# Gates and head norms of a recurrent unit as 64 by 64 products in quarters of the TensorE array

**Profiler page.** How to read it: one execution, slowest core, us unless ns; L and a number is a source line. 1 busy time by engine, 2 the same in 40 slices (tenths; PEclk the granted TensorE clock), 3 DMA queues, 4 the chain that set the end, 5 groups by cost and what they waited for, 6 DMA issues and landing times.

```text
span 974.5 us, 16049 instructions; the slowest of 8 cores (971.5 to 974.5 us)
## 1 busy us (share of the span) xinstructions
PE 953.3 (98%) x4468; PEld 436.0 (45%) x4468; DVE 757.3 (78%) x772; ACT 761.0 (78%) x1053; POOL 149.5 (15%) x279
## 2 busy tenths in 40 slices
PE   5899999999999999999999999999999999999997
PEld 3444444444444444444444444444444444444443
DVE  4599999997887787787788787778777777777644
ACT  6699999998887877887878877877877878877522
POOL 2222222221111111111111111111100000100000
PEclk9999999999999999999999999999999999999999
DMA  8987777786445566445566445555334454230342
GB/s 213 152 143 150 135 130 135 134 148 142 102 105 116 107 135 135 106 103 112 109 140 132 104 102 118 109 119 106 71 74 87 108 109 92 70 79 23 129 154 106
DMA packets 47462, 113.14 MB, mean 116 GB/s; under 512 B 28177, under 2 KB 28305, under 8 KB 43538
## 3 DMA queue, kind: packets, MB, share of 16 engines
q0 software_dynamic: 7344, 54.79, 34.1%
q1 hardware_dynamic: 39314, 56.90, 19.8%
q10 hardware_dynamic: 720, 0.43, 0.2%
HBM read 143.83 MB, written 16.78 MB: 165 GB/s over the span
## 4 chain that ended last, share of the span: by engine, by line
PE 94%; DMA 2%; ACT 1%; issue 1%; DVE 1%; SPq 0%; POOL 0%; ACTq 0%; DVEq 0%; POOLq 0%
PE ps L417 66%; PE ps L494 22%; PE ps L452 3%; DMA Y<-x 2%; PE ps L463 1%; PE ps L458 1%; DVE cB L891 0%; SPq L229 0%; ACT junk L604 0%; DVE cB L897 0%; PE ps L430 0%; POOL sti L312 0%; DVE cA L877 0%; ACT cY L694 0%; ACT l L688 0%
## 5 line engine op out<-in xcount | busy, mean ns | idle before, releaser
L417 PE MATMUL ps<-xnT,wbuf 128*128 128x512 bf16 x3056 | 677.7, 379 | 0.9 <-ACT l L635 0.5
L417 PEld LDWEIGHTS ps<-xnT,wbuf 128*128 128x128 bf16 x3056 | 298.9, 98 | 361.6 <-issue 3.1
L494 PE MATMUL ps<-wout,Y 128*128 128x512 bf16 x1024 | 229.0, 379 | 0.0
L494 PEld LDWEIGHTS ps<-wout,Y 128*128 128x128 bf16 x1024 | 100.1, 98 | 120.9 <-issue 0.6
L862 DVE SCALAR_TENSOR_TENSOR l<-l,PAR,l 128x1024 f32<-128x1024 f32 x96 | 123.0, 1281 | 11.5 <-ACT l L635 5.0
L988 DVE TENSOR_TENSOR xr<-ps,xr 128x512 f32<-128x512 f32 x56 | 38.5, 690 | 88.5 <-PE ps L494 88.5
L716 ACT ACTIVATE l<-ps,epsb 128x512 f32<-128x512 f32 x64 | 42.1, 697 | 72.1 <-PE ps L463 72.1
L317 POOL TENSOR_TENSOR sto<-sto,mhalf 128x1 f32<-128x1 f32 x31 | 32.5, 1049 | 360.9 <-DVE sto L960 360.9
L891 DVE SCALAR_TENSOR_TENSOR cB<-cA,PAR,cB 128x1024 f32<-128x1024 f32 x64 | 82.1, 1282 | 6.7 <-POOL cA L339 3.0
L942 DVE TENSOR_TENSOR_SCAN l<-l,HS 128x1024 f32<-128x1024 f32 x32 | 75.2, 2351 | 7.2 <-DVE l L934 7.2
L928 DVE SCALAR_TENSOR_TENSOR l<-l,l 128x1024 f32<-128x1024 f32 x32 | 39.1, 1223 | 39.3 <-ACT l L670 39.3
(11 more groups left out here) (86 smaller groups left out, 1029.4 us busy)
## 6 DMA issues: line engine op xcount, KB each, us to landing
wbuf<-w_in_r POOLq DMA_DIRECT2D x30, 1536.0 KB, 14.5
xin<-x SPq DMA_DIRECT2D x28, 512.0 KB, 4.4
xr<-x SPq DMA_DIRECT2D x28, 512.0 KB, 14.2
out<-xr SPq DMA_DIRECT2D x27, 512.0 KB, 2.7
Y<-x SPq DMA_DIRECT2D x8, 512.0 KB, 10.4
wout<-w_out_r POOLq DMA_DIRECT2D x8, 512.0 KB, 15.5
wbuf<-w_in_r POOLq DMA_DIRECT2D x12, 256.0 KB, 12.6
out<-xin SPq DMA_DIRECT2D x4, 512.0 KB, 2.7
```

The source lines that it names most:

```text
L417: last = h.matmul(b, lhsT=wbuf[s][:, kk, k, :], rhs=xnT[m % 2][:, k, half(i)], start=(k == 0), stop=(k == NK - 1))
L494: last = h.matmul(bank[b], lhsT=y_block(m, t, c), rhs=wout[:, c, half(i)], start=(c == 0), stop=(c == 15))
```

**Old kernel.**

| what | value |
| --- | --- |
| median of 3 runs | 975.45 us (974.35 to 976.32) |
| the profiled execution | 975.56 us, span of its slowest core 974.5 us |
| granted TensorE clock, all cores | 0.998 to 1.0 of full speed |
| busy: PE, DVE, ACT, POOL | 953.3, 757.3, 761.0, 149.5 us |
| chain that ended last | PE 94%, DMA 2%, ACT 1%, issue 1%, DVE 1% |
| gate products (L452) | 128 of 379 ns, no idle time before them |
| head norm sums of the recurrent part (L463) | 64 of 379 ns, no idle time before them |
| ScalarE's logarithm of the head norm (L716) | 72.1 us idle before it, ended by PE L463 |
| first projections of X (L430) | 4.4 us idle before them, 2.7 of it ended by the DMA of `wbuf` |
| spreading the gate weights (L1019), two copies | 0.8 us, 419 ns each |

**Task.**

```python
def rg_lru_mixer(x_in, conv_w, conv_b, w_a, b_a, w_i, b_i, lam):
    u = causal_depthwise_conv(x_in, conv_w) + conv_b
    uh = u.reshape(bsz, s, N_LRU_HEADS, LRU_HEAD_DIM)          # 16 heads of 64 channels
    r = jax.nn.sigmoid(jnp.einsum('bshd,hde->bshe', uh, w_a).reshape(bsz, s, d) + b_a)
    i = jax.nn.sigmoid(jnp.einsum('bshd,hde->bshe', uh, w_i).reshape(bsz, s, d) + b_i)
    log_a = RG_LRU_C * r * jax.nn.log_sigmoid(lam)
    a = jnp.exp(log_a)
    drive = jnp.sqrt(-jnp.expm1(2.0 * log_a)) * (i * u)
    _, h = lax.associative_scan(_lru_combine, (a, drive), axis=1)
    return h

xn = rms_norm(h, ln_g)                                         # x: (8, 4096, 1024)
proj = jnp.einsum('bsd,de->bse', xn, w_in)                     # six blocks of 1024 columns
y_conv = short_conv_mixer(b_gate, c_gate, x_conv, conv_w)      # b * conv3(c * x)
y_conv = headwise_rms_norm(y_conv, 8, conv_out_g) * jax.nn.silu(g_conv)
y_lru = rg_lru_mixer(x_lru, ...)
y_lru = headwise_rms_norm(y_lru, 16, lru_out_g) * jax.nn.silu(g_lru)
y = jnp.concatenate([y_conv, y_lru], axis=-1)
h = h + jnp.einsum('bse,ed->bsd', y, w_out)
return rms_norm(h, final_g)
```

**Modification.** From unit 9 on, each gate and each sum of squares of the recurrent part is two 64x64 by 64x512 products instead of one 128x128 by 128x512. For the first half of the tokens they use the two diagonal quarters of the array. For the second half the two 64-channel blocks are written to `lUH` exchanged (head 0 in partitions 64 to 127 and the other way round), and the products use the other two quarters, with a second copy of the gate weights, `gwx`. The cast of u and the square of h are therefore three instructions of 512 tokens, two of them over 64 partitions, where they were one of 1,024. At the start, GpSimd issues the casting load of the X weights first and without waiting for a tile of x, the load of the XC weights moves behind tile 3, the loads of `ones` and `blk` move from ScalarE's queue to SyncE's, and the transposes of tile 4 go ahead of the first XC projection.

```diff
+    gwx = sb("gwx", [128, 2, 8, 64], BF16)
...
+    def by_block(u):
+
+        return u >= 9
...
     def sp_program(h):
         h.wait_ge(d_wk[0][KINDS.index("GC")], 16)
+        h.dma_start(out=ones[:], in_=ones_d).then_inc(d_nrm, 16)
+        h.dma_start(out=blk[:], in_=blk_d).then_inc(d_nrm, 16)
...
     def pool_program(h):
         h.memset(one_row, 1.0).then_inc(p_one, 1)
+        cast_kind(h, 0, 0)
...
-        for k, g in enumerate((0, 2, 5, 6, 7)):
+        for k, g in ((1, 3), (2, 5), (3, 6), (4, 7)):
             h.wait_ge(d_x0[g], 16)
             cast_kind(h, 0, k)
...
     def gate(h, u, gi, i):
...
         h.wait_ge(v_U, 4 * u + 4)
+        if by_block(u):
+            if i == 1:
+                h.wait_ge(v_gw, 4)
+                h.wait_ge(v_UX, 2 * (u - 8))
+            last = None
+            for two in range(2):
+                chans, rows = slice(two * 64, (two + 1) * 64), slice((two ^ i) * 64, (two ^ i) * 64 + 64)
+                w = gw[rows, gi, u % 8, chans] if i == 0 else gwx[rows, gi, u % 8, :]
+                last = h.matmul(bank[b][chans, :], lhsT=w, rhs=lUH[rows, half(i)], start=True, stop=True)
+            last.then_inc((e_R, e_I)[gi], 1)
+            return
         h.matmul(bank[b], lhsT=gw[:, gi, u % 8, :], rhs=lUH[:, half(i)], start=True, stop=True).then_inc(
...
     def norm_lru(h, u, i):
         b = aux_free(h, "NL", 2 * u + i)
         h.wait_ge(a_H2, u + 1)
-        h.matmul(bank[b], lhsT=blk[:], rhs=lUH[:, half(i)], start=True, stop=True).then_inc(e_NL, 1)
+        if not by_block(u):
+            h.matmul(bank[b], lhsT=blk[:], rhs=lUH[:, half(i)], start=True, stop=True).then_inc(e_NL, 1)
+            return
+        if i == 1:
+            h.wait_ge(a_HX, 2 * (u - 8))
+        last = None
+        for two in range(2):
+            chans, rows = slice(two * 64, (two + 1) * 64), slice((two ^ i) * 64, (two ^ i) * 64 + 64)
+            last = h.matmul(bank[b][chans, :], lhsT=ones[rows, chans], rhs=lUH[rows, half(i)], start=True, stop=True)
+        last.then_inc(e_NL, 1)
...
     def pe_program(h):
             if u == 0:
+                transposes(h, 4)
                 proj(h, u, 1)
-                transposes(h, 4)
...
     def sq_h(h, u):
...
+        h.activation(out=lUH[:, half(0)], in_=l2[u % 2][:, half(0)], func=AF.Square).then_inc(a_H2, 1)
+        for two in range(2):
+            chans, rows = slice(two * 64, (two + 1) * 64), slice((two ^ 1) * 64, (two ^ 1) * 64 + 64)
+            h.activation(out=lUH[rows, half(1)], in_=l2[u % 2][chans, half(1)], func=AF.Square).then_inc(a_HX, 1)
...
     def act_program(h):
-        h.dma_start(out=ones[:], in_=ones_d).then_inc(d_nrm, 16)
-        h.dma_start(out=blk[:], in_=blk_d).then_inc(d_nrm, 16)
...
     def cast_u(h, u):
...
+        h.tensor_copy(out=lUH[:, half(0)], in_=l2[u % 2][:, half(0)]).then_inc(v_U, 1)
+        for two in range(2):
+            chans, rows = slice(two * 64, (two + 1) * 64), slice((two ^ 1) * 64, (two ^ 1) * 64 + 64)
+            h.tensor_copy(out=lUH[rows, half(1)], in_=l2[u % 2][chans, half(1)]).then_inc(v_UX, 1)
...
+    def spread_exchanged(h):
+        for two in range(2):
+            h.tensor_copy(out=gwx[slice((1 - two) * 64, (2 - two) * 64), :, :, :].rearrange("p a c e -> p (a c) e"),
+                          in_=gw_in[two * 64:(two + 1) * 64, :, :]).then_inc(v_gw, 1)
...
     def dve_program(h):
                 spread_gates(h)
                 cast_u(h, u)
+                spread_exchanged(h)
                 mul_c(h, u, 0)
```

More of the change, by code:

```diff
@@ L109, in build_program @@
     e_R, e_I, e_NC, e_NL, e_T, e_O, e_g = (sem("e_" + k) for k in ("R", "I", "NC", "NL", "T", "O", "g"))
-    (a_X, a_U, a_XC, a_SL, a_SC, a_TR, a_TI, a_A, a_A2, a_Y2, a_LM, a_M, a_LC, a_RC, a_H2, a_LL, a_RL, a_SQ, a_par, a_g, a_LI, a_RI, a_XT) = (
+    (a_X, a_U, a_XC, a_SL, a_SC, a_TR, a_TI, a_A, a_A2, a_Y2, a_LM, a_M, a_LC, a_RC, a_H2, a_LL, a_RL, a_SQ, a_par, a_g, a_LI, a_RI, a_XT, a_HX) = (
         sem("a_" + k) for k in ("X", "U", "XC", "SL", "SC", "TR", "TI", "A", "A2", "Y2", "LM", "M", "LC", "RC", "H2", "LL",
-                                "RL", "SQ", "par", "g", "LI", "RI", "XT"))
+                                "RL", "SQ", "par", "g", "LI", "RI", "XT", "HX"))
     a_last, v_last, a_end, v_end, d_end = (sem(k) for k in ("a_last", "v_last", "a_end", "v_end", "d_end"))
-    (v_U, v_CX, v_CV, v_Y, v_YM, v_NC, v_IU, v_DR, v_H, v_HM, v_NL, v_IS, v_XN, v_XT, v_O, v_OS, v_F, v_par, v_gw) = (
-        sem("v_" + k) for k in ("U", "CX", "CV", "Y", "YM", "NC", "IU", "DR", "H", "HM", "NL", "IS", "XN", "XT", "O",
+    (v_U, v_UX, v_CX, v_CV, v_Y, v_YM, v_NC, v_IU, v_DR, v_H, v_HM, v_NL, v_IS, v_XN, v_XT, v_O, v_OS, v_F, v_par, v_gw) = (
+        sem("v_" + k) for k in ("U", "UX", "CX", "CV", "Y", "YM", "NC", "IU", "DR", "H", "HM", "NL", "IS", "XN", "XT", "O",
                                 "OS", "F", "par", "gw"))
@@ L253, in load_r @@
         else:
-            h.wait_ge(v_gw, 2)
+            h.wait_ge(v_gw, 4)
         h.dma_start(out=buf[:], in_=x_d[g * 128:(g + 1) * 128, :]).then_inc(sr, 16)
@@ L631, in tap_x @@
         if u >= 2 and i == 0:
-            h.wait_ge(a_H2, u - 1)
+            if by_block(u - 2):
+                h.wait_ge(a_HX, 2 * (u - 10))
+            else:
+                h.wait_ge(a_H2, u - 1)
             h.wait_ge(v_HM, u - 1)
@@ L698, in sq_h @@
         h.wait_ge(e_I, 2 * u + 2)
-        h.activation(out=lUH[:], in_=l2[u % 2][:], func=AF.Square).then_inc(a_H2, 1)
+        if not by_block(u):
+            h.activation(out=lUH[:], in_=l2[u % 2][:], func=AF.Square).then_inc(a_H2, 1)
+            return
+        h.activation(out=lUH[:, half(0)], in_=l2[u % 2][:, half(0)], func=AF.Square).then_inc(a_H2, 1)
+        for two in range(2):
+            chans, rows = slice(two * 64, (two + 1) * 64), slice((two ^ 1) * 64, (two ^ 1) * 64 + 64)
+            h.activation(out=lUH[rows, half(1)], in_=l2[u % 2][chans, half(1)], func=AF.Square).then_inc(a_HX, 1)
     def ln_c(h, u, i):
@@ L868, in cast_u @@
             h.wait_ge(e_NL, 2 * u)
-        h.tensor_copy(out=lUH[:], in_=l2[u % 2][:]).then_inc(v_U, 1)
+        if not by_block(u):
+            h.tensor_copy(out=lUH[:], in_=l2[u % 2][:]).then_inc(v_U, 1)
+            return
+        h.tensor_copy(out=lUH[:, half(0)], in_=l2[u % 2][:, half(0)]).then_inc(v_U, 1)
+        for two in range(2):
+            chans, rows = slice(two * 64, (two + 1) * 64), slice((two ^ 1) * 64, (two ^ 1) * 64 + 64)
+            h.tensor_copy(out=lUH[rows, half(1)], in_=l2[u % 2][chans, half(1)]).then_inc(v_UX, 1)
     def mul_c(h, u, i):
```

**Effect.** About level: a run takes 0.46% less time than it did.

The changed kernel takes 971.05 us (median of 6 runs, 970.43 to 971.67) against 975.75 us for the kernel before beside it (974.35 to 976.49): a ratio of 0.9954, 95% interval 0.9944 to 0.9964, that is 3.5 to 5.5 us faster. The predicted time was 967.5 us, with a range of 960.5 to 976.5 us.

A forecast was written before the change was run, and what follows sets the result against it. The prediction took TensorE to bound the kernel from unit 9 on. From 975.75 us before, 7.4 us saved over 23 units and 0.5 us at the start gave 967.5 us, between 960.5 and 976.5.

The forecast's parts named there:

- TensorE sets the pace from unit 9 on: Unit 9 to the end: products follow without a gap, the chain of waits is 94% TensorE, so slots removed shorten the time.
- 0.4 and 0.7: Units 9 to 31: extra us a unit for VectorE's cast (mostly hidden) and ScalarE's square (hidden), split into three passes.
- the four quarters work at once: Gates and norm sums, units 9 to 31: four quarter products share one 216 ns slot, removing 648 ns a unit, 14.9 us.
- The changeovers between whole-array and quarter products: Four a unit in units 9 to 31: likeliest loss 326 ns a unit, leaving 23 x 0.32 = 7.4 us saved.
- upper bound of 4 x 163 = 652 ns: Changeovers, per unit: product of 379 ns less slot of 216; would cancel everything and leave 975 us, given 15%.
- ScalarE's longer squares: Norm sums, units 9 to 31: some 0.7 us more a unit, hidden because ScalarE idles 72 us for them in all.
- The start: Start of the kernel: DMA issues off the chain, weight copy onto it and earlier X weights, counted as 0.5 us gained.
- two issues off the chain: Start of the kernel: two DMA issues of ScalarE leave the chain, 0.85 us.
- the copy of the gate weights onto it: Start of the kernel: the exchanged copy puts about 0.84 us on VectorE where the chain passes it.

**Why the prediction was right in direction and too high in size.**

The forecast was 8 us faster (967.5 us, between 960.5 and 976.5); 4.7 us came (971.05 against 975.75 us). The main cause is TensorE's queue: from unit 9 on the mean step between units went from 29.353 to 29.167 us, 0.187 us in each of 23 units, because the four products of a gate, two for each half of the tokens, run on four different quarters of the array in one slot of 0.216 us. With both halves on the two diagonal quarters, and as many instructions, the kernel took 985.22 us.

- That TensorE sets the pace from unit 9 on, so that its slots come off the end: right. VectorE's cast grew by 0.58 us a unit and ScalarE's square by 0.82 us, and from unit 9 to 31 neither made TensorE wait. The forecast had 0.4 and 0.7.
- That the four quarters work at once and save 648 ns a unit before any loss: right. The products of one gate start within 10 ns of each other, and the next group 0.23 us later.
- The changeovers between whole-array and quarter products, four a unit, sized at half of an upper bound of 4 x 163 = 652 ns: this is the term that was mis-sized. The loss is 648 - 187 = 461 ns a unit, two ways in and two out of 0.23 us a pair. One more pair, made by putting a single whole-array product between the gates of R and I, cost 0.232 us a unit, and the kernel took 976.84 us: as slow as before the change. The bound came from the 379 ns of a product less its slot of 216, and the loss stayed under it; taking half of it was a guess, where 70% would have been true.
- That loss was counted over the unit and not by visit to the quarters. The gates bring eight quarter products to a visit, in two slots instead of four: 0.432 us saved, 0.23 lost, 0.20 kept. The norm sums bring four, in one slot instead of two: 0.216 saved, 0.23 lost. So a third of the rewritten products, two of six in a unit, pay nothing. With the gates in quarters and the norm sums whole, the step shrank by 0.201 us a unit, more than with both.
- ScalarE's longer squares were called hidden, by 72 us of idle time for the norm sums in all. In the last unit they are not: there TensorE's second norm sum waits for ScalarE, and with the changeover the stretch from its output products to the final block of 256 of them grew from 4.03 to 5.20 us; with the norm sums whole and the square in one piece it was 4.04. The forecast left this 1.2 us out; an idle time summed over 32 units said nothing about the one that has no projections to hide behind.
- The start, forecast at 0.5 us: with the start alone the kernel took 974.31 against 975.91 us, 1.6 us faster (0.6 to 2.5). The wait for the X weights (3.7 us on core 3) went away, and 1.7 us of it came back in the wait for normalised tiles of x. By core, in the profiled executions of the whole change, unit 8 came between 3.9 us earlier (core 5) and 1.1 us later (core 7). The load of x on the chain became shorter on some cores (16.92 to 9.05 us on core 5) and longer on others (5.84 to 13.21 on core 7, 6.61 to 10.64 on core 3); what decides it is not shown. The forecast read the start from core 5 alone, and its parts (two issues off the chain, 0.85 us, and the copy of the gate weights onto it, 0.84) were not tried one by one.

Together: 1.6 for the start, 4.0 for units 9 to 31, 0.3 for the last gates, less 1.2 at the end, 4.7 us. The agreement to a tenth is luck, since the start is known to 1 us only. It is luck, too, that the 1.1 us by which the start was forecast too low and the 1.2 us left out at the end cancel: the forecast is 3.2 us too high in all, and the changeovers alone are 3.1 of it (7.4 us forecast for units 9 to 31, 4.3 measured).

The Trainium skill (TensorEngine Tiling, "Key Properties") says that changing the tiling mode drains the array, with no figure. The traces agree that a changeover costs time, 0.23 us for in and out. What makes it up stays open. TensorE's weight loads (PEld) for the gates, before (L452) and then after (L470):

```profile
512.88 0.74 PEld L452 LDWEIGHTS ps<-lUH,gw 128*128 128x128 bf16 x4
```

```profile
510.28 0.11 PEld L470 LDWEIGHTS ps<-lUH,gw 64*64 64x64 bf16 x2 [0.42 <-issue]
```

Before the change the first load began 0.21 us ahead of its product (513.09); at the first quarter product it begins 0.01 us ahead (510.29), and 0.10 us after the slot of the last whole product has ended (510.18). A weight load of 104 ns that is no longer hidden would explain as much as an array that has to empty before the load can start; no run here separates the two.

**What to carry to other kernels.**

Small products in quarters of the array pay by the visit: count the slots saved in one uninterrupted run of quarter products and take off what getting in and out costs, here about 0.23 us. A visit that saves one slot of 0.216 us gains nothing, one that saves two keeps nearly half; so it should pay to bring such products together before splitting more of them (no run here tried that). And for any work that is added to an engine with idle time, look at the last iteration by itself: what hides it in the middle may be missing there.

**What the runs showed of the hardware.**

- A changeover between whole-array and quarter products costs TensorE 0.10 to 0.12 us at each end, whether one whole-array product or 24 stand ahead of it: 0.232 us for one added pair.
- Two quarter products that read different 64-partition halves wrote the two partition halves of one PSUM bank at the same time (two starts at 510.29, 400 ns each), with no delay between them.
- A block of 64 partitions moved to the other 64 by a cast (422 ns) or a square (628 ns) costs as much as 128 partitions of the same 512 columns (422 and 630 ns): exchanging the blocks costs instructions, not a slower one. Without the exchange the same 64-partition instructions took 416 and 627 ns.
